# Low parts of the weights: every block halved between VectorE and POOL, in place of whole blocks in turn

**Profile.** The page is one execution under the profiler, slowest core; times in us unless marked ns, Lnnn a source line. Parts: engine busy times, 40 slices in busy tenths (PEclk is TensorE's granted clock), DMA queues, the critical chain, the costliest instruction groups (busy, mean ns, idle before and its releaser), DMA issues. The chain is left out here.

```text
span 3028.0 us, 42761 instructions
## 1 busy us (share of the span) xinstructions
PE 2653.2 (88%) x17634; PEld 2420.2 (80%) x17634; DVE 1371.6 (45%) x2021; ACT 1421.4 (47%) x2077; POOL 964.3 (32%) x438
## 2 busy tenths in 40 slices
PE   7998888987989999988799789998678899778898
PEld 7978778976889899887689668897665788766896
DVE  3325545655243243365455643432343564343663
ACT  4446433634444454463345343544343664443664
POOL 3433213422434434332134124343210334211333
PEclk9999889988999999998799889999876999887999
DMA  5544301522545555442015135555320455421454
GB/s 184 187 154 140 98 1 34 176 70 70 195 147 181 193 157 187 154 139 71 1 58 182 41 99 180 168 183 174 112 85 26 125 163 189 123 69 56 126 166 140
DMA packets 330045, 378.55 MB, mean 125 GB/s; under 512 B 25078, under 2 KB 265596, under 8 KB 329852
## 3 DMA queue, kind: packets, MB, share of 16 engines
q1 hardware_dynamic: 327424, 371.14, 38.9%
q10 hardware_dynamic: 2428, 4.69, 0.5%
HBM read 374.68 MB, written 1.06 MB: 124 GB/s over the span
## 5 line engine op out<-in xcount | busy, mean ns | idle before, releaser
L241 POOL TENSOR_TENSOR w_lo<-raw,w_hi 128x1024 fp32r<-128x1024 f32 x354 | 868.5, 2456 | 1629.3 <-ACT w_hi L219 1629.3
L405 PE MATMUL psum<-x_split,w_hi 128*128 128x256 f32 (+1 forms) x3688 | 1058.8, 287 | 29.9 <-POOL w_lo L241 24.2
L406 PE MATMUL psum<-x_split,w_hi 128*128 128x256 f32 (+1 forms) x3688 | 1047.8, 284 | 0.0
L407 PE MATMUL psum<-x_split,w_lo 128*128 128x256 f32 (+1 forms) x3688 | 1047.5, 284 | 0.0
L219 ACT CAST w_hi<-raw 128x1024 fp32r<-128x1024 f32 x708 | 734.0, 1046 | 447.7 <-PE psum L438 316.2
L229 DVE TENSOR_TENSOR w_lo<-raw,w_hi 128x1024 fp32r<-128x1024 f32 x354 | 508.9, 1438 | 727.5 <-ACT w_hi L219 727.5
L405 PEld LDWEIGHTS psum<-x_split,w_hi 128*128 128x128 f32 (+1 forms) x3688 | 711.6, 193 | 41.0 <-issue 19.0
L406 PEld LDWEIGHTS psum<-x_split,w_hi 128*128 128x128 f32 (+1 forms) x3688 | 711.4, 193 | 0.2
L407 PEld LDWEIGHTS psum<-x_split,w_lo 128*128 128x128 f32 (+1 forms) x3688 | 710.9, 193 | 0.0
L436 PE MATMUL psum<-w_hi,x_split 128*128 128x512 f32 x976 | 383.8, 393 | 15.2 <-POOL w_lo L241 11.4
L438 PE MATMUL psum<-w_hi,x_split 128*128 128x512 f32 x976 | 382.5, 392 | 0.0
(11 more groups left out here) (293 smaller groups left out, 2646.9 us busy)
## 6 DMA issues: line engine op xcount, KB each, us to landing
raw<-in_w_in SPq DMA_DIRECT2D x448, 256.0 KB, 3.0
raw<-in_ffn_w_in SPq DMA_DIRECT2D x352, 256.0 KB, 3.1
raw<-in_ffn_w_out SPq DMA_DIRECT2D x176, 256.0 KB, 2.9
raw<-in_w_up SPq DMA_DIRECT2D x176, 256.0 KB, 3.1
raw<-in_w_down SPq DMA_DIRECT2D x88, 256.0 KB, 3.0
raw<-in_ssm_w_branch SPq DMA_DIRECT2D x64, 256.0 KB, 3.1
raw<-in_dn_w_branch SPq DMA_DIRECT2D x32, 256.0 KB, 3.0
raw<-in_w_out SPq DMA_DIRECT2D x32, 256.0 KB, 3.1
```

Source lines behind the costliest of these rows:

```text
L241: self.nc.gpsimd.tensor_tensor(self.lo[b % SPL][:, :], self.raw[b % RAW][:, :], self.hi[b % SPL][:, :].bitcast(F32), ALU.subtract).then_in ...
L405: nc.tensor.matmul(out, hi, xh, start=first, stop=False, skip_group_check=True)
L406: nc.tensor.matmul(out, hi, xl, start=False, stop=False, skip_group_check=True)
L407: return nc.tensor.matmul(out, lo, xh, start=False, stop=final, skip_group_check=True)
```

**Timings so far.**

| what | value |
|---|---|
| median of three runs | 3026.49 us (3021.83 to 3037.96) |
| the profiled execution | 3029.52 us, its span 3028.0 us |
| busy share: PE / PEld / DVE / ACT / POOL | 88 / 80 / 45 / 47 / 32 % |
| mean granted TensorE clock | 0.915 |
| POOL's low parts, 354 | 868.5 us, 2456 ns each |
| VectorE's low parts, 354 | 508.9 us, 1438 ns each |
| ScalarE's casts to w_hi, 708 | 734.0 us, 1046 ns each |
| convolution taps of the first block, VectorE, 288 | 159.4 us, 618 ns each |
| TensorE's waits that POOL's low part ended | 24.2 us (24 times) and 11.4 us (6 times) |
| starts of POOL's low parts, one per unit, in a convolution stage | 544.12, 550.47 us |

**Computes.**

```python
h = h + 0.5 * swiglu(rms_norm(h, ffn1_norm[l]), ffn1_w_in[l], ffn1_w_out[l])
u = rms_norm(h, mix_norm[l])
(z_s, xbc, dt_s, qkv, z_d, b_d, a_d, gate_s, gate_d) = jnp.split(u @ w_in[l], split_points, axis=-1)
# mamba2_branch:   xbc = silu(causal_depthwise_conv(xbc, conv_w, conv_b)), 4 taps
# deltanet_branch: qkv = silu(causal_depthwise_conv(qkv, conv_w)), 4 taps
...
u = causal_depthwise_conv(h @ w_up, conv_w) + conv_b      # second block, 3 taps
g, val = jnp.split(u, 2, axis=-1)
return (gelu(g) * val) @ w_down
```

**Modification.** Every block's low part is made in two halves of 512 columns: VectorE makes the first, POOL the second, both after the block's `w_hi`. TensorE and SyncE wait for both halves. The places of the calls in the engines' programs are the same.

```diff
     def split(self, b):
-        return (self.w_lo_dve if b % 2 else self.w_lo_pool).at(b)
+        return self.w_lo_dve.at(b), self.w_lo_pool.at(b)
...
     def dve_lo(self):
...
-        if b % 2:
-            self.nc.vector.wait_ge(*self.w_hi.at(b))
-            self.nc.vector.tensor_tensor(self.lo[b % SPL][:, :], self.raw[b % RAW][:, :],
-                                         self.hi[b % SPL][:, :].bitcast(F32), ALU.subtract).then_inc(
-                                             *self.w_lo_dve.up(b))
+        cols = slice(0, BLK // 2)
+        self.nc.vector.wait_ge(*self.w_hi.at(b))
+        self.nc.vector.tensor_tensor(self.lo[b % SPL][:, cols], self.raw[b % RAW][:, cols],
+                                     self.hi[b % SPL][:, cols].bitcast(F32), ALU.subtract).then_inc(
+                                         *self.w_lo_dve.up(b))
...
     def pool_lo(self):
...
-        if b % 2 == 0:
-            self.nc.gpsimd.wait_ge(*self.w_hi.at(b))
-            self.nc.gpsimd.tensor_tensor(self.lo[b % SPL][:, :], self.raw[b % RAW][:, :],
-                                         self.hi[b % SPL][:, :].bitcast(F32), ALU.subtract).then_inc(
-                                             *self.w_lo_pool.up(b))
+        cols = slice(BLK // 2, BLK)
+        self.nc.gpsimd.wait_ge(*self.w_hi.at(b))
+        self.nc.gpsimd.tensor_tensor(self.lo[b % SPL][:, cols], self.raw[b % RAW][:, cols],
+                                     self.hi[b % SPL][:, cols].bitcast(F32), ALU.subtract).then_inc(
+                                         *self.w_lo_pool.up(b))
...
     def pe_block(self):
...
-        self.nc.tensor.wait_ge(*self.split(b))
+        for half in self.split(b):
+            self.nc.tensor.wait_ge(*half)
...
         if b >= RAW:
-            nc.sync.wait_ge(*k.split(b - RAW))
+            for half in k.split(b - RAW):
+                nc.sync.wait_ge(*half)
```

**Predicted.** It took ScalarE and VectorE in turn to bound the convolution units, and TensorE the plain feed-forward stages. Units +29 us, second block's steps +15 and TensorE's waits -10 led to 3060 us, range 3005 to 3092.

**Effect.** The edit cost 0.98% of the run time.

The changed kernel took 3058.15 us (median of four runs, 3051.46 to 3063.63), the kernel before 3026.35 us beside it: ratio 1.0098, 95% interval 1.0062 to 1.0134, so 0.98% slower and clear of 1. The profiled execution took 3063.63 us, its span is 3062.3 us, the mean granted TensorE clock 0.913 (0.915 before).

A forecast was written before the change was run, and what follows sets the result against it.

The forecast's parts named there:

- VectorE and POOL don't run beside each other on such operands: Convolution taps: a VectorE operation with two SBUF operands doesn't run beside a POOL operation; low part ended 1.09 us after POOL's.
- ScalarE and VectorE in turn, not TensorE, set a unit's length: Projections feeding the convolutions: units follow every 6.35 us, TensorE needs 5.76; ScalarE and VectorE close the loop.
- POOL's odd half would get in between chained taps: Convolution units: POOL's odd half, ready at 546.39 amid the taps, takes about 1.15 us out of them.
- The way to the other side: POOL's half runs after the chained taps: they lose 0.5, units near 5.8 us, about 2995 us; faster overall given 0.2.
- The sizes: Loop losses: +0.6 us a unit, +29 us over 48; second block's feed-forward +0.7 us a step, +15 us over 22.
- The term for TensorE's waits: TensorE's waits for POOL's low parts, 35.6 us in all, shrink a little: some -10 us.
- loop terms: Tap losses in the first block's units, +29 us, and in the second block's feed-forward steps, +15 us.

**Why the prediction was right.**

The main cause of the measured outcome, 3058.15 against 3026.35 us: in the stages with convolution taps VectorE's taps and POOL's subtraction of low parts exclude each other, and halving every block put a POOL instruction into the midst of the taps, on the loop that sets the length of a unit. With the halves taken out of those stages alone, and left in 524 of 708 blocks, the kernel came to 3033.57 us; with the halves kept but POOL's odd one moved behind the taps for the blocks of the first block's 48 units, to 3028.18 us; the kernel before took 3032.58 us beside both.

- That VectorE and POOL don't run beside each other on such operands was read from the trace of before: VectorE's subtraction that began at 12.35 us ended 1.09 us after POOL's. It held in all runs: the six taps took 2.47 us with POOL's odd half out of the way, 3.31 before, 3.74 after, 4.60 with a whole POOL block among them. The Trainium skill's page "SBUF — State Buffer", section "Who interferes with whom", says that a VectorE instruction with two inputs in SBUF contends with a GpSimd instruction that reads SBUF, and the same page, section "SBUF: two separate sides", that the pair of ports which the two engines share is an exclusive lock and the loser blocks fully; the trace agrees to within 0.12 us (the subtraction ended 1.09 us after POOL's and takes 1.21 alone).
- That ScalarE and VectorE in turn, not TensorE, set a unit's length held: the unit was 3.04 us plus the taps in four kernels, down to the point where TensorE's 5.76 us for 48 matmuls took over (5.77 us measured).
- That POOL's odd half would get in between chained taps held: it started 0.53 us behind its predecessor, with the taps under way, and took 1.30 us, hardly more than the 1.26 us of an undisturbed half. The way to the other side, that it would have to wait for the end of the taps, didn't come about; made to wait there, it gave 3028.18 us, not the 2995 us named for it: it then ran into the even block's halves (a unit of 6.01 and not 5.8 us), and the last two of a stage's twelve units kept the old taps. The 2995 us is moreover about what the units alone give (0.55 us over 48 units off 3026.49 is 3000, with the 10 us of waits 2990); the second block's stage, where the same reckoning takes off another 37 us, is not in it.
- The sizes were too large, and partly made up for by what was left out. A unit grew by 0.44 us, not 0.6: against 2.43 us in a unit with no POOL instruction beside its taps (at 241.97 us before), the taps lost 0.88 us before and 1.31 after, where 1.05 and 1.65 were reckoned. A step of the second block's stage grew by 0.36 us (12.84 to 13.20 between casts of the hidden values), not 0.7, which is 8 us over 22 steps in place of 15. Nor did all 48 units count in full: the streams of matmuls over those stages grew by 3.2 and 4.6 us in the first layer and about as much in the second, about 16 us and not 29, where 48 times 0.44 is 21; that TensorE enters each stage with blocks in hand and that the z and zd units, the projections behind those with taps, run without any fits this and was not tested.
- The term for TensorE's waits was incomplete. Its waits for POOL's low parts, 35.6 us, were to shrink by some 10 us; they shrank by 8.0, to 27.6 us (23.3 + 4.3). But each block now hangs on VectorE's program too, and the waits for VectorE's low parts, which the sum left out, rose from 3.2 to 23.4 us (18.3 + 5.1), so that both together went from 38.8 to 51.0 us. Of a saving nothing is seen in the time: outside the loops with taps the kernel came out some 8 us dearer (31.8 less 24), where 10 us cheaper was forecast.
- What was dearer there stands beside a lower granted clock of TensorE, for which the prediction had no term. From the first cast of the attention's projections to the next stage's the time went from 34.50 to 36.71 us in the one layer and from 34.72 to 37.20 in the other. In the first of them all of it lies ahead of a VectorE copy (`forget`): the same 84 matmuls, with TensorE busy throughout, took 9.59 us at a granted clock of 1.00 (2.4 GHz) before and 11.78 us at 0.80, a part of them at 1.2 GHz, after (first before, then after; stretch, its length, busy us of PE, PEld, DVE, ACT, POOL, granted clock, DMA share, GB/s):

```profile
2191.48:2201.07 9.59, 9.55 (x84) 9.46 (x83) 2.58 (x2) 5.48 (x8) 4.75 (x2) 1.00 0.55 163
...
2215.04:2226.82 11.78, 11.74 (x84) 11.65 (x83) 2.84 (x4) 5.49 (x8) 6.52 (x4) 0.80 0.60 173
```

With whole blocks and the parity swapped the first of these stages took 36.28 us as well, at a granted clock of 0.86 (0.95 before, 0.86 after), so it is not the halving that made it longer. The state-space stage took 92.8 us for 90.8 in both layers, at a granted clock of 0.74 for 0.77, with VectorE, ScalarE and POOL busy as long as before. The two stages together make 8.7 us over both layers. What lowered the clock was not tried.

- The time of 3060 us for 3058 is thus partly luck: loop terms of 44 us where some 24 were measured, and other stages about 8 us dearer where 10 us cheaper was forecast.

**What to carry to other kernels.**

Before work is divided evenly between VectorE and POOL, look at what VectorE does at that moment on the path that closes a loop: if its operations read two operands from SBUF, as the taps here do, a POOL instruction that falls among them takes most of its length out of them (a whole block of 2.55 us took 2.17, a half of 1.30 with 0.44 us of another 1.31), and its place matters more than an even division. Halves of the same blocks placed behind the taps brought the kernel to 0.999 of the time before, halves among the taps to 1.0098, whole blocks among them to 1.0265. A helper engine's share in such a stage belongs where the partner engine waits for something else.

**What the runs showed of the hardware that was not expected.**

Which of the two engines loses isn't plain from the start times. In the state-space stage POOL's product and a small VectorE product (`ssm_xe`) begin 0.07 us apart, POOL first, in the kernel before and in the one with odd blocks whole on VectorE. Before, VectorE and POOL:

```profile
637.90 0.41 DVE L1881 TENSOR_TENSOR ssm_xe<-ssm_xd,cols 128x256 f32<-128x256 f32 x1
...
637.83 1.62 POOL L2110 TENSOR_TENSOR ssm_cs<-ssm_cs,qkv 128x512 f32<-128x512 f32 x1 [10.60 <-ACT ssm_cs L1324]
```

With odd blocks whole on VectorE (3030.98 us), the same two; and the eight instances of that product in the stage (duration min/median/max in ns), before and then in this kernel:

```profile
633.59 1.48 DVE L1888 TENSOR_TENSOR ssm_xe<-ssm_xd,cols 128x256 f32<-128x256 f32 x1
...
633.52 1.28 POOL L2117 TENSOR_TENSOR ssm_cs<-ssm_cs,qkv 128x512 f32<-128x512 f32 x1 [7.89 <-ACT ssm_cs L1331]
...
L1881 DVE TENSOR_TENSOR ssm_xe<-ssm_xd,cols x8: 415/870/1328, 637.9 to 705.7; 128x256 f32<-128x256 f32 x8
...
L1888 DVE TENSOR_TENSOR ssm_xe<-ssm_xd,cols x8: 1323/1398/1484, 633.6 to 705.6; 128x256 f32<-128x256 f32 x8
```

In the first POOL waited (1.62 us for 1.28), in the second VectorE did (1.48 us for 0.41), and TensorE waits for that product: from it to the next one 4.67 us pass in place of 3.59 (633.59 to 638.26, 637.90 to 641.49), and the stage took 95.2 us in place of 90.8, in each of two layers. The eight instances fall into two groups. In four of them POOL starts 0.22 us ahead, and VectorE waited in all of these, in every kernel run here (1.32 to 1.33 us). In the other four POOL starts 0.07 to 0.08 us ahead, and either engine can be the one that waits. The Trainium skill's page "SBUF — State Buffer", section "Who interferes with whom", says that issue order decides who blocks; the group with 0.22 us agrees, the starts in the other can't show it, since they have the same order whoever waits.

No instruction of this stage was edited in any of these kernels. In the kernel with halves everywhere but in the stages with taps (3033.57 us) VectorE waited in all four of the close pairs of one layer and in two of the other, so the winner changes within one run; what sets it was not tried. Nor does it alone set the stage's time: that kernel took 93.8 and 93.6 us there, and the kernel after the change, in which POOL waited in the same four pairs as before, 92.8 us at the lower clock named above. The largest difference seen, 4.4 us in each of two layers, is some 9 us.
